# Decoder step kernel: samples' steps and heads' last decays spread once for all groups, and each group's token norms spread through memory

## The chip, the cores and the metric

The kernel runs on one core of one Trainium2 chip. The metric is the device time of one execution in microseconds (us). Engines are named as the profile names them: PE is the matmul engine (PEld its weight loads), DVE the vector engine, ACT the scalar engine, POOL the GpSimd engine, SP the engine that issues most DMAs. A tile has up to 128 partitions (rows); `ps` is the accumulator memory of eight banks that PE writes, all other tiles named here lie in the on-chip buffer.

## The reference, cut to what matters

One step of a decoder layer for 512 prompt tokens and 8 sample tokens (T = 520). The change touches only the SSD branch (a Mamba-2 layer with 8 groups of 4 heads):

```python
dt = softplus(dt_raw + dt_bias)                    # a step for each token and head
A = -exp(a_log)                                    # a rate for each head
# prompt, in 4 chunks of 128 tokens
a_cum = cumsum(dt_c * A, axis=2)
h_new = (h * exp(ak[:, -1])[..., None, None]       # the chunk's last decay, per head
         + einsum('blgn,blgr,blgrp->bgrpn', Bk, exp(ak[:, -1:] - ak), xk))
# samples, one token each
h = h * exp(dtt * A)[..., None, None] + einsum('bgrp,bgn,bgr->bgrpn', xt, Bt, dtt)
# after both: one norm for each token and group of 256 channels
yg = yg * rsqrt(mean(yg * yg, axis=-1, keepdims=True) + EPS)
```

Everything is float32.

## The kernel before

The kernel is one program with an instruction list written by hand for each engine; semaphores order the engines against each other. It opens with the input norm and the projections of the indexer, then sparse attention, then the SSD branch, then the merge and the feed-forward layer. The SSD stage takes from about 366 to 940 us of the trace. It is a loop over the eight groups 0 to 7: group 0 and group 7 stand as straight code, groups 1 to 6 are one loop body. Group numbers below count from 0.

PE's order in a group g (function `group` of the PE block) is written out. D(0) to D(5) are six projection tiles for group g + 1 (in group 7 for the gates that follow), 32 matmul instructions each at line L445; they stand between the steps so that PE has work while others prepare the next step:

- D(0) first half, `step_aux`, D(0) second half, `step_norm` of group g - 1 (sums of squares, L473), D(1);
- `spread_norm` (L481, L482) of group g - 1, then `step_turn` (transposes L969, L974), D(2);
- `step_decode` (L986, copies the samples' B and C rows to all partitions), D(3), `step_cb` (L994), and from there the chunks of the recurrence (`step_a` L1003, `step_y` L1016 to L1022) between pieces of D(4) and D(5).

`step_aux` transposes small tiles and, at L947, L948 and L952, multiplies the selector tile `gs` by the rows of steps and decays, so that each partition gets the values of its head: `dts` (the samples' steps), `dAs` (the samples' decays) and `alast`, `ealast` (the last decay of each chunk and its exponential). ACT copies them out of `ps` (L1427 to L1433).

The norm of group g - 1 is finished inside group g: POOL adds the two tiles of squares (L2113), PE sums over partitions (L473), ACT takes roots (`root_norm`, L489, after loading another function table), DVE inverts (`recip_norm`, L495, into `rt`: 128 partitions by 4 columns and 8 by 1), PE spreads the 520 values over all partitions (`spread_norm`), ACT copies them into `rbg` (`copy_norm`, L499, L500), and DVE multiplies (`norm`, L1778). 

DVE's order in a group is: 12 convolution steps (L1795), a small difference for the decays (L1799), four gate products (L1802, called silu below; each waits for ACT's tanh, L1440), `recip_norm`, one step of a top-k search (`top`, lines L1756 to L1765: a maximum, its index, its removal), `norm` of group g - 1, then xdt (L1813), L1819, two more `top` steps, and from L1832 the samples' recurrence, whose last read of `ps` frees `step_cb` on PE. POOL's samples' convolution (L2125 to L2135) frees the first tanh; then POOL decays the samples' states in two products of 1024 columns (L2140).

SP's order in a group (`group_io`): stores of the convolution state, the next group's convolution state, one 1 MB weight load (it waits for the end of D(1)), the store of the samples' states (waits for DVE), further weights, states, selectors.

## Time and profile before

| quantity | value |
|---|---|
| three timed runs | 1704.91, 1708.19, 1714.98 us |
| their median | 1708.19 us |
| span of the profiled execution | 1706.2 us |
| PE busy | 1613.2 us |
| DVE busy | 945.4 us |
| ACT, POOL busy | 385.8, 217.5 us |
| mean granted clock of PE | 0.962 of full speed |

The span runs from the first to the last instruction of one profiled execution; it lies inside the spread of the timed runs, 2.0 us under their median. A busy share over the whole span mixes stages: the top-k rounds and the SSD groups keep DVE busy nine tenths of the time, while in the feed-forward layer it has half the time free. What a change in the SSD loop is worth has to be read from the groups themselves.

### The profile page before, as it was taken

What the parts mean: (1) busy time and instruction counts of PE and PEld (TensorE: products, weight loads), DVE (VectorE), ACT (ScalarE), POOL (GpSimd) and SP (SyncE); (2) the same over time, 40 slices, a digit from 0 to 9 for tenths busy, and PEclk for the clock granted to TensorE, in tenths of its full rate; (3) what the DMA queues carried; (4) which work ended last, traced back from release to release, by engine and by line L of the source; (5) the groups of instructions that cost most, each with busy time, mean ns of one, the idle gap of its engine ahead of it and who ended that gap; (6) DMA issues with size and microseconds to landing.
All of it is one profiled execution on the core that took longest, in us unless ns stands there. A gap on an engine that the chain in (4) does not pass through costs nothing. (4 is left out here: it accounts for less than half of the span.)

```text
span 1706.2 us, 21557 instructions
## 1 busy us (share of the span) xinstructions
PE 1613.2 (95%) x8115; PEld 1362.1 (80%) x8115; DVE 945.4 (55%) x1570; ACT 385.8 (23%) x851; POOL 217.5 (13%) x224
## 2 busy tenths in 40 slices
PE   6998998899999899998998999999989999999997
PEld 5886786787877778777886888888858888888885
DVE  3313886349898898989987100012465555555332
ACT  3113316322243432434333011000111101110002
POOL 1000110022231322313222150000000000000000
PEclk7999999999999999999988999899979999999998
DMA  6111114123133131331212443212212232312211
GB/s 205 50 37 51 37 50 114 39 83 100 54 90 98 56 96 45 94 99 32 85 46 74 145 130 99 75 52 77 86 59 75 74 99 75 99 44 68 74 62 50
DMA packets 153489, 131.21 MB, mean 77 GB/s; under 512 B 11410, under 2 KB 149938, under 8 KB 153410
## 3 DMA queue, kind: packets, MB, share of 16 engines
q1 hardware_dynamic: 150610, 121.93, 23.7%
q0 software_dynamic: 2816, 8.39, 1.7%
q8 instruction: 46, 0.75, 0.2%
q14 instruction: 17, 0.14, 0.0%
HBM read 117.26 MB, written 13.27 MB: 77 GB/s over the span
## 5 line engine op out<-in xcount | busy, mean ns | idle before, releaser
L445 PE MATMUL ps<-xn,ring 128*128 128x260 f32 (+1 forms) x2752 | 637.5, 389 | 5.9 <-ACT work L1303 1.9
L445 PEld LDWEIGHTS ps<-xn,ring 128*128 128x128 f32 (+1 forms) x2752 | 522.8, 192 | 91.9 <-ACT work L1303 2.3
L445 PE MATMUL ps<-ssm_o,ring 128*128 128x260 f32 x512 | 114.6, 386 | 0.0
L445 PEld LDWEIGHTS ps<-ssm_o,ring 128*128 128x128 f32 x512 | 98.2, 192 | 15.3
L1166 PE MATMUL ps<-uT,ring 128*128 128x260 f32 x352 | 85.0, 385 | 0.0
L2146 POOL TENSOR_TENSOR ring<-ring 128x512 f32<-128x512 f32 x32 | 40.5, 1267 | 333.6 <-ACT ring L1409 333.6
L1166 PEld LDWEIGHTS ps<-uT,ring 128*128 128x128 f32 x352 | 67.5, 192 | 10.6
L1756 DVE MAX8 work<-work 8x8 f32<-8x2049 f32 x32 | 72.8, 2275 | 0.7
L1761 DVE FIND_INDEX8 dix<-work 8x8 uint32<-8x2049 f32 x32 | 72.8, 2274 | 0.0
L1763 DVE MATCH_REPLACE8 work<-work 8x2049 f32<-8x2049 f32 x32 | 72.5, 2267 | 0.0
L1894 DVE SCALAR_TENSOR_TENSOR work<-work 128x520 f32<-128x520 f32 x8 | 5.6, 700 | 118.7 <-ACT work L1499 118.7
L1795 DVE SCALAR_TENSOR_TENSOR work<-work 128x512 f32<-128x512 f32 x96 | 67.0, 768 | 7.3 <-ACT work L1419 7.3
L2007 DVE TENSOR_TENSOR work<-ps,work 128x260 f32<-128x260 f32 x30 | 12.9, 429 | 90.8 <-PE ps L1166 90.8
L445 PE MATMUL ps<-uT,ring 128*128 128x260 f32 x256 | 58.8, 392 | 0.4 <-DVE uT L1944 0.4
L445 PEld LDWEIGHTS ps<-uT,ring 128*128 128x128 f32 x256 | 49.9, 196 | 8.5 <-DVE uT L1944 0.5
L1545 ACT ACTIVATE work<-ps 128x260 f32<-128x260 f32 x30 | 11.6, 388 | 194.7 <-PE ps L1166 194.7
L1405 ACT ACTIVATE ring<-ps,work 128x128 f32<-128x128 f32 x128 | 36.6, 368 | 79.2 <-PE ps L1003 79.2
L1983 DVE SCALAR_TENSOR_TENSOR work<-work 128x520 f32<-128x520 f32 x8 | 5.6, 700 | 83.3 <-ACT work L1535 83.3
L1540 ACT ACTIVATE work<-ps 128x260 f32<-128x260 f32 x30 | 11.6, 388 | 175.2 <-PE ps L1182 88.6
L1379 ACT ACTIVATE work<-ps 128x520 f32<-128x520 f32 x32 | 18.2, 594 | 129.5 <-PE ps L445 129.5
L1182 PE MATMUL ps<-xn,ring 128*128 128x260 f32 x176 | 45.2, 398 | 1.9 <-DVE xn L528 1.6
L1166 PE MATMUL ps<-uT,work 128*128 128x260 f32 x176 | 45.2, 398 | 1.7 <-DVE uT L1976 1.7
(380 smaller groups left out, 2550.6 us busy)
## 6 DMA issues: line engine op xcount, KB each, us to landing
ring<-in_w_in SPq DMA_DIRECT2D x34, 1024.0 KB, 5.3
ring<-in_w_ffn_gate SPq DMA_DIRECT2D x11, 1024.0 KB, 5.3
ring<-in_w_ffn_up SPq DMA_DIRECT2D x11, 1024.0 KB, 5.3
ring<-in_w_in SPq DMA_DIRECT2D x16, 512.0 KB, 5.4
work<-in_state_ssm SPq DMA_DIRECT2D x16, 512.0 KB, 6.3
out<-work SPq DMA_DIRECT2D x16, 512.0 KB, 4.0
ring<-in_w_ssm_br SPq DMA_DIRECT2D x8, 1024.0 KB, 7.9
ring<-in_w_attn_br SPq DMA_DIRECT2D x4, 1024.0 KB, 7.8
```

What stands on the lines that cost most here:

```text
L445: mm = pe.matmul(ps[0:m, 2 * pair + h, 0:TH], lhs[k], rhs[k][:, h * TH:(h + 1) * TH], start=(k == 0), stop=(k == len(lhs) - 1))
L1166: mm = pe.matmul(ps[:, banks(q)[bank], 0:TH], lhs[m], rhs[m], start=start and m == 0, stop=stop and m == len(lhs) - 1, skip_group_check=True)
L1182: mm = pe.matmul(ps[:, banks(q)[0], 0:TH], a[0][m], b[0][m], start=m == 0, stop=False, skip_group_check=True)
L1379: act.activation(two(raw[:, i, 3:T + 3]), tile_out(i % 2), ACT.Copy).then_inc(S("dense_read"), 1)
L1405: act.activation(M2[:, c % 2, r * P:(r + 1) * P], abc[:, r * P:(r + 1) * P], ACT.Relu, scale=-1.0, bias=atg[:, c, r:r + 1]).then_inc(S("E_ ...
L1540: act.activation(out[0][:, TH:T], ps[:, banks(q)[0], 0:TH], ACT.Copy).then_inc(S("s1_copied"), 1)
L1756: v.max(best, row).then_inc(S("dtop_max"), 1)
L1761: v.max_index(dix[:], best, row).then_inc(S("dtop_index"), 1)
L1763: v.match_replace(row, best, row, -3.3e38).then_inc(S("dtop_cut"), 1)
L1795: v.scalar_tensor_tensor(xc[:, i, 0:SEQ], raw[:, i, t:t + SEQ], cw[:, 5 * i + t:5 * i + t + 1], xc[:, i, 0:SEQ], ALU.mult, ALU.add).then_i ...
L2007: v.tensor_tensor(out[0][:, TH:T], ps[:, banks(q)[1], 0:TH], out[0][:, TH:T], ALU.add).then_inc(S("combined"), 1)
L2146: g.tensor_tensor(m, m, CBm[:, c:c + 1, :].broadcast_to((P, 4, P)), ALU.mult).then_inc(S("M_ready"), 1)
```

## The change

Two things, both in the SSD branch.

First, the values that each group picked out of the steps and decays with its selectors are now made once, before the attention stage. DVE builds a parity tile and a pair mask from the identity and masks the samples' steps, the samples' summed decays and the last decays of the chunks by head; PE spreads each of the three with one matmul (32 rows, 128 columns); ACT copies or exponentiates them into `dts_all`, `dAs_all`, `alast_all` and `ealast_all`. The eight selector matmuls of `step_aux` and ACT's four small copies go from every group. The selector tile shrinks from 768 to 512 columns.

Second, in groups 1 to 7 the norms of group g - 1 are spread by DMA: SP stores `rt` to a row of 520 values in device memory (512 single values, then 8) and loads that row back to all 128 partitions as `rbg`. PE's `spread_norm` and ACT's `copy_norm` go from these groups; the spreading after the last group stays. With it, ACT takes the roots ahead of the tanhs, DVE inverts ahead of the four silu products, and DVE's `norm` moves behind `top` steps 1 and 2, next to the samples' recurrence.

```diff
@@ PE, opening @@
+            pe.wait_ge(S("vector_mark"), GIDX_READY)
+            pe.matmul(ps[:, 6, P:2 * P], parity, dt_by_pair, start=True, stop=True)
+            pe.matmul(ps[:, 6, 2 * P:3 * P], parity, da_by_pair, start=True, stop=True)
+            pe.matmul(ps[:, 6, 3 * P:4 * P], ones[0:32, :], a_by_head, start=True, stop=True).then_inc(S("tensor_mark"), 1)
@@ ACT, opening @@
+            act.activation(by(dts_all), ps[:, 6, P:2 * P], ACT.Copy)
+            act.activation(by(dAs_all), ps[:, 6, 2 * P:3 * P], ACT.Exp)
+            act.activation(by(alast_all), ps[:, 6, 3 * P:4 * P], ACT.Copy)
+            act.activation(by(ealast_all), ps[:, 6, 3 * P:4 * P], ACT.Exp).then_inc(S("tok_copied"), 1)
@@ PE, step_aux @@
-                pe.wait_ge(S("gs_in"), 16 * g + 16)
-                for j in range(2):
-                    sel = gs[:, 512 + j * P:512 + (j + 1) * P]
-                    pe.matmul(ps[:, 4, 96 + NB * j:96 + NB * (j + 1)], sel, dtT[0:32, SEQ:T], start=True, stop=True)
-                    pe.matmul(ps[:, 4, 112 + NB * j:112 + NB * (j + 1)], sel, acT[0:32, SEQ:T], start=True, stop=True)
-                for r in range(4):
-                    mm = pe.matmul(ps[:, 4, 384 + 4 * r:388 + 4 * r], gs[:, r * P:(r + 1) * P], acT[0:32, P - 1:SEQ:P],
-                                   start=True, stop=True)
@@ PE, step_turn and group @@
                 if prev:
-                    pe.wait_ge(S("norm_copied"), 2 * g + 2)
+                    pe.wait_ge(S("norm_root"), 2 * g + 2)
...
                 D(1)
-                if prev:
-                    spread_norm(pe, g)
                 step_turn(g, prev)
@@ ACT, group @@
-                act.activation(alast.rearrange("p r c -> p (r c)"), ps[:, 4, 384:400], ACT.Copy).then_inc(S("alast"), 1)
-                act.activation(ealast.rearrange("p r c -> p (r c)"), ps[:, 4, 384:400], ACT.Exp).then_inc(S("alast"), 1)
-                act.activation(dts, ps[:, 4, 96:112].rearrange("p (i c) -> p i c", c=NB), ACT.Copy).then_inc(S("dts_ready"), 1)
-                act.activation(dAs, ps[:, 4, 112:128].rearrange("p (i c) -> p i c", c=NB), ACT.Exp).then_inc(S("aux_read"), 1)
+                act.activation(sct, ps[:, 4, 0:96].rearrange("p (i c) -> p i c", c=24), ACT.Copy).then_inc(S("sct_ready"), 1)
+                if prev:
+                    root_norm(act, g, 256, 32 * g - 32)
...
-                if prev:
-                    root_norm(act, g, 256)
...
-                if prev:
-                    copy_norm(act, g, rbg)
@@ SP @@
+            def spread_norm_rows(g):
+                sp.wait_ge(S("norm_recip"), 2 * g + 2)
+                with nc.allow_non_contiguous_dma(reason="one value per token"):
+                    sp.dma_start(norm_row[0, 0:SEQ].rearrange("(b p) -> p b", p=P), rt[:, 0:4]).then_inc(S("norm_stored"), 16)
+                    sp.dma_start(norm_row[0, SEQ:T].rearrange("(p o) -> p o", o=1), rt[0:NB, 4:5]).then_inc(S("norm_stored"), 16)
+                sp.wait_ge(S("norm_stored"), 32 * g)
+                sp.dma_start(rbg, norm_row[0].partition_broadcast(P)).then_inc(S("norm_in"), 16)
...
                 next(ws, None)
+                if prev:
+                    spread_norm_rows(g)
                 store_state(g)
```

The first `next(ws, None)` above is the 1 MB weight load; the store of the samples' states stands behind the new steps.

DVE in group 7 (straight code; the loop body reads the same), from the small difference to the samples' recurrence. Before:

```order
327 L1799 TENSOR_TENSOR work<-work 128x16 [waits alast]
328 L1802 SCALAR_TENSOR_TENSOR work<-work 128x520 [waits th_ready] x4
329 L495 RECIPROCAL rt<-rt 128x4 [waits norm_root]
330 L495 RECIPROCAL rt<-rt 8x1
331 L1756 MAX work<-work 8x8 [waits dtop_cut]
332 L1778 SCALAR_TENSOR_TENSOR ssm_o<-work,cwg 128x520 [waits norm_copied]
333 L1778 SCALAR_TENSOR_TENSOR ssm_o<-work,cwg 128x520
334 L1813 TENSOR_TENSOR xdt<-ps,work 128x512 [waits turned]
```

The same place now:

```order
339 L1833 TENSOR_TENSOR work<-alast_all,work 128x16
340 L504 RECIPROCAL rt<-rt 128x4 [waits norm_root]
341 L504 RECIPROCAL rt<-rt 8x1
342 L1839 SCALAR_TENSOR_TENSOR work<-work 128x520 [waits th_ready] x4
343 L1787 MAX work<-work 8x8 [waits dtop_cut]
344 L1845 TENSOR_TENSOR xdt<-ps,work 128x512 [waits turned]
345 L1845 TENSOR_TENSOR xdt<-ps,work 128x512
346 L1851 TENSOR_TENSOR ring<-xdt,work 128x1024 [waits xdt_ready,wexp_ready]
347 L1792 MAX_INDEX dix<-work 8x8 [waits dtop_max,dtop_kept]
348 L1794 MATCH_REPLACE work<-work 8x2049
349 L1796 CAST work<-dix 8x8 [waits dtop_index]
350 L1813 SCALAR_TENSOR_TENSOR ssm_o<-work,cwg 128x520 [waits norm_in]
```

The inversions stand ahead of the four silu products, and the two products of `norm` (L1778, now L1813) have gone from behind the maximum to behind the third `top` step, where they wait for the loaded row.

PE in group 7, from the end of D(1) to D(2). Before:

```order
483 L481 MATMUL ps<-cst,rt 128x128 [waits norm_recip]
484 L481 MATMUL ps<-cst,rt 128x128 x3
485 L482 MATMUL ps<-cst,rt 128x8
486 L969 MATMUL ps<-cst,work 128x128 [waits silu_done,ctok_ready]
488 L974 MATMUL ps<-cst,work 128x128 [waits norm_copied]
```

The same place now:

```order
470 L988 MATMUL ps<-cst,work 128x128 [waits silu_done,ctok_ready]
471 L988 MATMUL ps<-cst,work 128x128 x3
472 L993 MATMUL ps<-cst,work 128x128 [waits norm_root]
473 L993 MATMUL ps<-cst,work 128x128 x7
```

What PE waits for first after D(1) is the third silu product, where it was DVE's inverted roots.

ACT in the loop body, from the small copy to the first tanh. Now:

```order
191 L1451 ISA [waits aux_done]
192 L1452 ACTIVATE ring<-ps 128x256 [waits sout_out]
193 L1453 ACTIVATE work<-ps 128x96
194 L496 ISA [waits norm_summed]
195 L498 ACT_TABLE_LOAD
196 L498 ACTIVATE rt<-ps,eps 128x4 [waits norm_stored]
197 L498 ACTIVATE rt<-ps,eps 8x1
198 L1457 ISA
199 L1462 ACT_TABLE_LOAD [waits dconv_done]
200 L1462 ACTIVATE work<-work 128x520 [waits conv_done]
```

The roots and their table load stood behind the tanhs before (L489), and the load back stood in the first chunk (L1407); now both loads stand ahead of the first tanh, the second behind the wait for POOL's samples' convolution.

## Rows read from the trace of the kernel before

**Rows 1.** Page, first part: busy us (share of the span) xinstructions of each engine.

```profile
PE 1613.2 (95%) x8115; PEld 1362.1 (80%) x8115; DVE 945.4 (55%) x1570; ACT 385.8 (23%) x851; POOL 217.5 (13%) x224
```

**Rows 2.** Windows: length, busy of PE, PEld, DVE, ACT, POOL, then PE's clock, DMA.

```profile
508.90:580.00 71.10, 66.63 (x387) 56.09 (x386) 64.44 (x77) 25.09 (x57) 19.23 (x19) 0.98 0.28 78
...
592.00:594.00 2.00, 2.00 (x11) 1.89 (x10) 1.39 (x3) 0.38 (x2) 0.00 (x0) 0.50 0.00 0
```

**Rows 3.** Waits of PE, 508 to 579 us (group 2): total, times, longest.

```profile
PE ps L481 <- DVE rt L495: 3.1, 1, 3.1
```

**Rows 4.** Waits of DVE in the same stretch.

```profile
DVE ring L1832 <- PE ps L986: 1.5, 1, 1.5
DVE rt L495 <- ACT rt L489: 1.1, 1, 1.1
DVE ssm_o L1778 <- ACT work L500: 0.9, 1, 0.9
```

**Rows 5.** Waits of DVE, 437 to 508 us (group 1).

```profile
DVE ring L1832 <- PE ps L986: 1.1, 1, 1.1
...
DVE ssm_o L1778 <- ACT work L500: 0.3, 1, 0.3
```

**Rows 6.** Waits of DVE, 865 to 936 us (group 7).

```profile
DVE ring L1832 <- PE ps L986: 3.6, 1, 3.6
```

**Rows 7.** Timeline, group 2, PE in `step_aux`: start, us, instruction.

```profile
501.32 0.38 PE L947 MATMUL ps<-work,gs 32*128 32x8 f32 x2
...
502.24 0.40 PE L950 MATMUL ps<-cst,ring 24*128 24x24 f32 x4
...
502.49 1.03 PE L952 MATMUL ps<-work,gs 32*128 32x4 f32 x8
```

**Rows 8.** Timeline, group 2, from D(1) to `step_cb`.

```profile
508.23 7.28 PE L445 MATMUL ps<-xn,ring 128*128 128x260 f32 x32
...
510.45 4.75 POOL L2140 TENSOR_TENSOR work<-work 128x1024 f32<-128x1024 f32 x2
510.58 1.16 ACT L1440 ACTIVATE work<-work 128x520 f32<-128x520 f32 x2 [4.74 <-POOL work L2135]
510.97 1.86 DVE L1799 TENSOR_TENSOR work<-work 128x16 f32<-128x16 f32 x1
512.76 3.61 DVE L1802 SCALAR_TENSOR_TENSOR work<-work 128x520 f32<-128x520 f32 x3
...
516.52 0.70 DVE L1802 SCALAR_TENSOR_TENSOR work<-work 128x520 f32<-128x520 f32 x1 [0.15 <-ACT work L1440]
516.61 1.28 ACT L489 ACT_TABLE_LOAD   x1
...
518.61 1.57 PE L481 MATMUL ps<-cst,rt 128*128 128x128 f32 x8 [3.09 <-DVE rt L495]
...
520.63 1.11 PE L969 MATMUL ps<-cst,work 128*128 128x128 f32 x4
...
531.93 1.23 DVE L1832 TENSOR_TENSOR ring<-ps,work 128x1024 f32<-128x1024 f32 x1 [1.51 <-PE ps L986]
...
540.90 1.16 PE L994 MATMUL ps<-work 128*128 128x128 f32 x8 [0.20 <-DVE ring L1843]
```

**Rows 9.** DMA issues: what, queue, count, KB each, median us from issue to landing.

```profile
uT<-in_w_ffn_down SPq DMA_DIRECT2D x2, 768.0 KB, 9.6
...
gs<-in_head_selectors SPq DMA_DIRECT2D x8, 96.0 KB, 5.1
ring<-in_w_in SPq DMA_DIRECT2D x2, 256.0 KB, 3.5
...
decode_scores<-work SPq DMA_DIRECT2D x1, 64.0 KB, 3.0
```

**Rows 10.** Timeline: DVE in the opening; PE's selector matmuls in group 2.

```profile
103.89 0.17 DVE L1639 SCALAR_TENSOR_TENSOR gidx<-ps,cst 128x16 uint32<-128x16 f32 x1 [43.15 <-PE ps L839]
...
541.99 1.15 PE L1003 MATMUL ps<-work,gs 32*128 32x128 f32 x8
```

More of the change, by code:

```diff
@@ L102, in build @@
         cst = sb("cst", [P, NK])
-        gs_all = sb("gs", [P, GSEL])
+        gs_all = sb("gs", [P, 512])
         gs = gs_all[0:32]
+        dts_all = sb("dts_all", [P, 16, NB])
+        dAs_all = sb("dAs_all", [P, 16, NB])
+        alast_all = sb("alast_all", [P, 32, 4])
+        ealast_all = sb("ealast_all", [P, 32, 4])
         vec = sb("vec", [P, 96])
@@ L184, in build @@
         sqsum = spz
+        parity, pair_of = gs_all[0:32, 0:P], gs_all[0:32, P:P + 16]
+        dt_by_pair, da_by_pair = gs_all[0:32, 144:272], gs_all[0:32, 272:400]
+        a_by_head = smp[0:32, 0:P]
         kvtok, o2 = O(0, 5, 512)
@@ L483, in spread_norm, with root_norm @@
                       start=True, stop=True).then_inc(S("norm_spread"), 1)
-        def root_norm(act, e, n):
+        def root_norm(act, e, n, stored=None):
             act.wait_ge(S("norm_summed"), e + 1)
+            if stored is not None:
+                act.wait_ge(S("norm_stored"), stored)
             for rows, cols in ((P, slice(0, 4)), (NB, slice(4, 5))):
@@ L495, in recip_norm, with copy_norm @@
                 v.reciprocal(rt[0:rows, cols], rt[0:rows, cols]).then_inc(S("norm_recip"), 1)
-        def copy_norm(act, e, out):
-            act.wait_ge(S("norm_spread"), e + 1)
+        def copy_norm(act, n, out):
+            act.wait_ge(S("norm_spread"), n + 1)
             act.activation(out[:, 0:SEQ], ps[:, 7, :], ACT.Copy).then_inc(S("norm_copied"), 1)
@@ L525, in rms_dve @@
             recip_norm(v, e)
-            v.wait_ge(S("norm_copied"), 2 * e + 2)
+            v.wait_ge(S("norm_copied"), 2 * (i and i + 1) + 2)
             for k in range(KT):
@@ L642, in _, with group_io @@
                 pass
-            def group_io(g, more, last=False):
+            def spread_norm_rows(g):
[5 more added lines that the diff above has]
+                sp.dma_start(rbg, norm_row[0].partition_broadcast(P)).then_inc(S("norm_in"), 16)
+            def group_io(g, prev, more, last=False):
                 store_conv(g)
@@ L679, in _ @@
             sp.dma_start(pgb32[:], page_table.rearrange("b n -> (b n)").partition_broadcast(P)).then_inc(S("pgb_in"), 16)
-            group_io(NG - 1, False, last=True)
+            group_io(NG - 1, True, False, last=True)
             load_sbr(0, (N_SBR + 2, N_SBR + 4))
@@ L1636, in _ @@
                                      0.0, ALU.mult, ALU.add).then_inc(S("a_summed"), 1)
+            for j in range(2):
+                chain(v.tensor_reduce(parity[:, 64 * j:64 * j + 1], ident[0:32, j:32:2], AX.X, ALU.add))
+            chain(v.tensor_reduce(pair_of, ident[0:32, 0:32].rearrange("p (j o) -> p j o", o=2), AX.X, ALU.add))
+            for j in range(2):
+                chain(v.tensor_copy(parity[:, 64 * j + 1:64 * j + 64], parity[:, 64 * j:64 * j + 1].broadcast_to((32, 63))))
+            v.wait_ge(S("a_summed"), 4)
+            for rows, out in ((dtT, dt_by_pair), (acT, da_by_pair)):
+                v.tensor_tensor(out.rearrange("p (j b) -> p j b", b=NB),
+                                rows[0:32, SEQ:T].unsqueeze(1).broadcast_to((32, 16, NB)),
+                                pair_of.unsqueeze(2).broadcast_to((32, 16, NB)), ALU.mult)
+            v.tensor_tensor(a_by_head.rearrange("p (h c) -> p h c", c=4),
+                            acT[0:32, P - 1:SEQ:P].unsqueeze(1).broadcast_to((32, 32, 4)),
+                            ident[0:32, 0:32].unsqueeze(2).broadcast_to((32, 32, 4)), ALU.mult).then_inc(S("vector_mark"), 1)
             v.wait_ge(S("tensor_mark"), PAGES_SPREAD)
@@ L1773, in z_gate, with norm @@
                     v.scalar_tensor_tensor(z, thz[:, j, :], 1.0, z, ALU.add, ALU.mult).then_inc(S("z_ready"), 1)
-            def norm(g):
-                v.wait_ge(S("norm_copied"), 2 * g + 4)
+            def norm(g, last=False):
+                if last:
+                    v.wait_ge(S("norm_copied"), 4)
+                else:
+                    v.wait_ge(S("norm_in"), 16 * g + 16)
                 for j in range(2):
@@ L1803, in group @@
                                            ALU.mult).then_inc(S("silu_done"), 1)
-                if prev:
-                    recip_norm(v, g)
-                    top(g, 0)
-                    norm(g - 1)
-                else:
-                    top(g, 0)
+                top(g, 0)
                 v.wait_ge(S("turned"), g + 1)
@@ L1822, in group @@
                 top(g, 1, 2)
+                if prev:
+                    norm(g - 1)
                 v.wait_ge(S("silu_done"), 4 * g + 4)
-                v.wait_ge(S("dts_ready"), g + 1)
-                v.tensor_tensor(xdts, xc[:, 0:2, SEQ:T], dts, ALU.mult).then_inc(S("xdts_ready"), 1)
+                v.tensor_tensor(xdts, xc[:, 0:2, SEQ:T], dts_all[:, bass.ds(2 * g, 2), :], ALU.mult).then_inc(S("xdts_ready"), 1)
                 v.wait_ge(S("xdts_ready"), g + 1)
@@ L1885, in _ @@
             recip_norm(v, NG)
-            norm(NG - 1)
+            norm(NG - 1, last=True)
             def gated(it, *js):
```

59 lines of the change are left out of this document (34 added, 25 removed).

## The prediction

> **What bounds the kernel now.** I read the page's first part, then windows of one group length, the waits of PE and DVE in single groups, and the timeline of group 2. The page makes PE look like the only bound: busy 95% of the span [rows 1]. In the SSD loop that is half the truth. In a window of 71.1 us, about one group, PE is busy 66.6 us and DVE 64.4 [rows 2]: two engines with little slack, and the question is which of them sets the pace where the change acts. The timeline answers it at three points. PE ends D(1) at 508.23 + 7.28 = 515.5 and idles 3.1 us until DVE's inverted roots let L481 start [rows 3, 8]. DVE idles 3.5 us between its last silu product and the samples' recurrence L1832: 1.1 for the roots, 0.9 for the spread norms, 1.5 for PE's L986 [rows 4]. And at L994 PE waits 0.20 us for DVE's recurrence [rows 8]: from there to the end of the group PE follows DVE, whose top-k steps and state updates leave almost no gap. So the length of a group is DVE's chain, and its loose part is those 3.5 us, all spent on the detour of the norm through ACT, DVE, PE and ACT.
>
> **Selectors, once.** In each of eight groups PE loses L947 and L948 (501.32 to 502.24, 0.9 us) and L952 (1.0 us) [rows 7]: 1.9 us a group, 15 us of PE time. But these stand ahead of D(1), and after D(1) PE waits anyway. It will reach `step_turn` at about 515.5 - 1.9 = 513.6 in group 2's clock and find the silu products not done. I count this at nothing in groups 1 to 7; the cover is PE's own wait, and if that wait were gone the 1.9 us would be a gain. Group 0 has no norm to spread; bounds -0.4 (the lock term below) to +1.9, taken as 0.
>
> The opening pays three matmuls of 32 rows and 128 columns. Eight instructions of that shape take 1.15 us [rows 10], and one matmul is two instructions, so six take 0.85 us, in a stretch where PE runs without gaps: -0.85. DVE's new masks stand in front of L1639, ahead of which DVE idles 43 us [rows 10]: nothing. ACT's four copies and a table load (1.28, as in [rows 8]) end long before the next projection tile needs ACT: nothing.
>
> **The norm's detour.** PE loses `spread_norm`, 518.61 to 520.63, 2.0 us, in groups 1 to 7. `step_turn` then waits for the third silu product. That one ended at 512.76 + 3.61 = 516.4; the transposes started at 520.63 [rows 8]. So PE can start some 4 us earlier, if the silu products come no later.
>
> They come a little later. L1799, a product of 16 columns, took 1.86 us and three silu products 3.61, while POOL ran two products from 510.45 to 515.20 [rows 8]: each engine stood still while the other was served, and one silu product slipped in between POOL's two. The inversions now stand in that gap. If POOL's second product gets in first, all three silu products follow its end instead of two of them: one product, 0.70, minus what they wait anyway. I take 0.4 us later, between 0 and 0.7; POOL's start, put back by one small copy because ACT now copies `sout` ahead of POOL's input, still falls inside DVE's last convolution step and moves nothing. The Trainium skill, page "SBUF — State Buffer", section "Who interferes with whom", says that a DVE instruction with two SBUF inputs and a GpSimd one that reads SBUF exclude each other for a whole instruction, first come first served, and that one with a single input does not take part. By that rule the inversions leave the gap to POOL and the later order holds; the 1.86 us for 16 columns agree with it.
>
> ACT's roots and table loads go ahead of the tanhs. The reload stands behind the wait for POOL's convolution, so the first tanh moves from 510.58 to about 511.9 and ends at 512.5; the first silu product could not start before 512.76 anyway. Counted at nothing, with 0.3 us of cover; beyond that it costs one for one.
>
> Now the samples' recurrence L1832, at 531.93 before. By DVE: last silu product ended at 517.2; from there 14.7 us, less 3.5 idle, less 0.2 for the inversions that have moved = 11.0; 517.2 + 0.4 + 11.0 = 528.6. By PE: the transposes follow the third silu product, 516.4 + 0.4 = 516.8, and took 11.3 us from L969 to L1832: 528.1. PE's clock adds to that: after the idle stretch the granted clock falls to 0.50 for a while (592 to 594 us, in group 3) [rows 2], the lower of its two levels, 1.2 GHz; part of that stretch fell on L481 and now falls on the transposes and D(2), some 0.5 us, giving 528.6 to 528.7. The two meet. I take 3.2 us a group, bounds 2.6 (clock and lock both at their worst) and 3.7 (neither). Past L1832 the order of PE against DVE is as before, so the gain is carried to the next group.
>
> Groups 2 to 6: 5 x 3.2 = 16.0. Group 1 has only 1.1 + 1.1 + 0.3 = 2.5 us of such waits [rows 4, 5] and gives 2.3. In group 7 DVE waits 3.6 us for PE [rows 6] and PE's own savings count; 3.2, bounds 2 and 5. Sum: 21.5 - 0.85 = 20.6 us.
>
> **The row through memory** has to hide. SP issues the 1 MB weights when D(1) ends (513.6 now), then the two stores, about 514.1. DVE reaches `norm` after the third `top` step, at 528.6 less 1.6 for its two products and a small one = 527.0: 12.9 us for two hops. The trace has no store of single values. Lower bound: the selectors, queued right behind a 1 MB load, landed 5.1 us after issue, and a 256 KB load 3.5 [rows 9]: 8.6 us. With the finest-grained store of the trace, the decode scores at 3.0 us, on top of the queue instead of inside it: 11.6. Upper bound: twice the slowest landing of the trace, 9.6 [rows 9]: 19.2. Hardly any weight traffic is in flight then, so I take 9 to 11.6: hidden, with 1 to 4 us left. SP is held about as long; behind it is the state store, which waits for the recurrence anyway.
>
> **Rivals.** (1) *The row is late.* The Trainium skill, page "DMA: Bandwidth & Descriptors", section "Specifications", says that transfers under 512 bytes make the DMA engine read, modify and write; here 520 pieces of four bytes go to neighbouring addresses. Worked out from the rows: each us beyond 12.9 holds DVE in `norm`, and with it the recurrence, by one us in seven groups. At 14.5 us half the gain is gone (within 0.5%); at 16 us it is zero; at 19.2 us it is 7 x 6.3 = 44 us against 20.6, slower: 1731. For it: no row shows such a store. Against: the margin. (2) *Silu products later by a whole POOL product,* 1.9 us more (half of 4.75, less its wait): the third starts `step_turn` late, 3.2 - 1.5 = 1.7 us a group, 11 us in all: 1697. (3) *PE is the bound after all,* as the page suggests: 8 x 1.9 + 7 x 2.0 + 7 x 3.1 of waits (the wait of group 2 for all, an upper bound) - 0.85 = 50 us, 1658. Against it stands DVE's chain, which has no more than 3.5 us a group to give. (4) *The clock* falls for longer because PE now waits for the silu products (513.6 to 516.9, 3.3 us, where it waited 3.1): inside the bounds above.
>
> **How the numbers follow.** From the span 1706.2 the sum gives 1685.6; the median of the three runs is 2.0 above the span, so 1687.6, called 1688. 0.5% is 8.5 us, about what a measurement of this kernel can tell from no change. Forecast 0.66; rival 2 0.14; rival 3 0.05; rival 1 0.15, half of it slower, half within 0.5%. Faster 0.84, same 0.09, slower 0.07. The range goes from all bounds at their best (2.5 + 5 x 3.7 + 5 + 1.9 - 0.85 = 27 us, 1681) with a little of rival 3, 1679, to rival 2 with a us of lateness, 1698.
>
> **What would show it.** In groups 2 to 6 the distance from one group's small difference (L1799, now L1833) to the next falls by about 3.2 us; DVE's waits at the roots, at `norm` and at L1832 (now L1865) are gone or under 0.5 us; PE's wait after D(1) is still about 3 us, now for the silu products; L1833 and the silu products still show POOL's stalls; the row lands 9 to 12 us after its first store and `norm` does not wait. A wait of DVE on `norm_in` would make rival 1 right; from the start of L1799 to the end of the third silu product were 5.4 us [rows 8], and over 6.5 would point to rival 2.

## The result, and the profile of the changed kernel

| kernel | median of the runs, us | ratio to the kernel before (95% interval) |
|---|---|---|
| before, 19 runs | 1710.01 (1704.91 to 1716.53) | 1 |
| changed, 19 runs | 1720.27 (1713.07 to 1727.33) | 1.0052 (1.0036 to 1.0067) |

The change costs half a per cent, 10 us by the medians, where 20 us of gain were forecast. The profiled execution has a span of 1719.4 us (before 1706.2) and a mean granted clock of 0.951 (before 0.962). What runs behind the last small difference (the last group included) took 828.6 to 843.0 us in the profiles of the versions below, at granted clocks of 0.951 to 0.971, so a few us between two versions are read here from the loop, from the first group's small difference to the last one's: 493.7 us before, 508.7 in the changed kernel. Below, the changed kernel's line numbers are used: L1833 is the small difference, L1839 the silu products, L1813 `norm`, L1865 the first read of the samples' recurrence, L1876 its last, L988 and L993 `step_turn`, L1005 `step_decode`, L1013 `step_cb`, L1024 `step_a`, L452 the projection tiles.

The page's first part answers to [rows 1]; PE and DVE do what the change says, they work less:

```profile
PE 1603.9 (93%) x7923; PEld 1355.5 (79%) x7923; DVE 933.6 (54%) x1578; ACT 374.4 (22%) x806; POOL 213.7 (12%) x224
```

The windows are one group long, groups 2 and 3, from one small difference to the next (columns as in [rows 2]; the last three are the granted clock, the DMA share and GB/s):

```profile
509.85:586.28 76.43, 68.00 (x362) 56.83 (x361) 63.00 (x77) 24.02 (x51) 18.83 (x19) 0.91 0.30 76
586.28:661.48 75.20, 66.40 (x362) 55.32 (x361) 62.90 (x78) 24.02 (x51) 18.83 (x19) 0.93 0.29 77
```

A group of the kernel before takes 71.3 us (L1799 at 510.97, then 582.29, 653.61, 724.98, 796.47 and 868.05). Groups 2 to 5 now take 75 to 76 us, although they hold less work; group 6, the only one of the loop body without a 1 MB load in front of the stores, takes 69.5. The waits of group 3 answer to [rows 3, 4] (at each line what waited and for what, then total us, times, longest):

```profile
PE ps L1013 <- DVE ring L1876: 4.3, 1, 4.3
DVE work L1892 <- PE ps L1043: 4.0, 3, 2.5
PE ps L988 <- DVE work L1839: 3.3, 1, 3.3
DVE ssm_o L1813 <- DMA work<-norm_row: 3.0, 1, 3.0
DVE work L1839 <- ACT work L1462: 2.0, 2, 1.9
...
DVE ring L1881 <- PE ps L1013: 0.9, 1, 0.9
```

DVE waits 3.0 us for the row in memory (15.2 us in groups 1 to 5 together; in group 1 it is 2.9, none in groups 6 and 7). That is the wait of rival 1. But three lines beside it weren't in the forecast: PE waits 4.3 us at `step_cb` for DVE, and later DVE waits 0.9 and 4.0 us for PE (of the 4.0, 0.8 stands in each of groups 1 to 6). The timeline shows why. SP's queue in group 3 (start, us, instruction; the load of the row is issued when both stores have landed), then DVE around it, with POOL's product and ACT's table load, and then PE, which answer to [rows 8]:

```profile
589.12 0.40 SPq L435 DMA_DIRECT2D ring<-in_w_in  x1
589.64 0.50 SPq L659 DMA_DIRECT2D norm_row<-rt  x1
590.18 0.40 SPq L660 DMA_DIRECT2D norm_row<-rt  x1
600.08 0.34 SPq L662 DMA_DIRECT2D work<-norm_row  x1
```

```profile
586.28 0.21 DVE L1833 TENSOR_TENSOR work<-alast_all,work 128x16 f32<-128x16 f32 x1
...
586.42 3.75 POOL L2175 TENSOR_TENSOR work<-work,dAs_all 128x1024 f32<-128x1024 f32 x2
586.54 1.28 ACT L1462 ACT_TABLE_LOAD   x1 [3.02 <-POOL work L2170]
...
588.50 2.83 DVE L1839 SCALAR_TENSOR_TENSOR work<-work 128x520 f32<-128x520 f32 x2 [1.88 <-ACT work L1462]
591.49 1.31 DVE L1839 SCALAR_TENSOR_TENSOR work<-work 128x520 f32<-128x520 f32 x2 [0.15 <-ACT work L1462]
...
605.09 1.43 DVE L1813 SCALAR_TENSOR_TENSOR ssm_o<-work,cwg 128x520 f32 x2 [2.98 <-DMA work<-norm_row]
...
606.73 1.23 DVE L1865 TENSOR_TENSOR ring<-ps,work 128x1024 f32<-128x1024 f32 x1
```

```profile
592.24 0.66 PE L988 MATMUL ps<-cst,work 128*128 128x128 f32 x4 [3.31 <-DVE work L1839]
592.73 1.04 PE L993 MATMUL ps<-cst,work 128*128 128x128 f32 x8
593.61 7.18 PE L452 MATMUL ps<-xn,ring 128*128 128x260 f32 x32
600.62 3.73 PE L1005 MATMUL ps<-cst,work 128*128 128x128 f32 x32
604.19 7.18 PE L452 MATMUL ps<-xn,ring 128*128 128x260 f32 x32
615.69 2.07 PE L1013 MATMUL ps<-work 128*128 128x128 f32 x8 [4.32 <-DVE ring L1876]
617.70 2.07 PE L1024 MATMUL ps<-work,gs 32*128 32x128 f32 x8
619.70 6.24 PE L452 MATMUL ps<-xn,ring 128*128 128x260 f32 x16
625.87 1.15 PE L1024 MATMUL ps<-work,gs 32*128 32x128 f32 x8
626.95 3.77 PE L452 MATMUL ps<-xn,ring 128*128 128x260 f32 x16
```

Read from the top: the stores need 10.4 us (589.64 to 600.08) and the load the rest, so `norm` starts 15.45 us after the first store, where 12.9 were to be had. PE has its tiles done at 611.4 and idles until DVE's late recurrence frees `step_cb`. Then PE itself is slow: L1013 takes 2.07 us where the same eight instructions took 1.16 [rows 8], `step_a` 2.07 where its next occurrence takes 1.15, and sixteen instructions of D(4) 6.24 where the next sixteen take 3.77. The granted clock says so (windows of that stretch and of the one after it):

```profile
615.80:625.80 10.00, 10.00 (x32) 8.13 (x32) 8.83 (x9) 2.15 (x6) 1.26 (x1) 0.55 0.93 233
626.00:630.00 4.00, 4.00 (x22) 3.50 (x23) 3.83 (x3) 2.15 (x6) 0.72 (x1) 1.00 0.00 0
```

PE had idled 4.3 us, then came ten microseconds mostly at the lower of its two levels (1.2 GHz), then again the upper one (2.4 GHz).

### The profile page after: what moved, and what is told of

Same layout as the page of the kernel before. It is cut to its first block and busy times, and to the rows that moved or that the text cites. A ratio compares the mean times of both kernels' runs of the same rounds, so it can differ in the third digit from the quotient of the medians.

```text
span 1719.4 us, 21208 instructions
## 1 busy us (share of the span) xinstructions
PE 1603.9 (93%) x7923; PEld 1355.5 (79%) x7923; DVE 933.6 (54%) x1578; ACT 374.4 (22%) x806; POOL 213.7 (12%) x224
## 5 line engine op out<-in xcount | busy, mean ns | idle before, releaser
L452 PE MATMUL ps<-xn,ring 128*128 128x260 f32 (+1 forms) x2752 | 646.2, 393 | 5.8 <-ACT work L1322 1.9
L452 PEld LDWEIGHTS ps<-xn,ring 128*128 128x128 f32 (+1 forms) x2752 | 529.6, 195 | 93.8 <-issue 3.2
L452 PE MATMUL ps<-ssm_o,ring 128*128 128x260 f32 x512 | 116.6, 391 | 0.0
L452 PEld LDWEIGHTS ps<-ssm_o,ring 128*128 128x128 f32 x512 | 99.9, 196 | 15.7
L1185 PEld LDWEIGHTS ps<-uT,ring 128*128 128x128 f32 x352 | 67.8, 193 | 10.5
L2042 DVE TENSOR_TENSOR work<-ps,work 128x260 f32<-128x260 f32 x30 | 12.9, 429 | 91.0 <-PE ps L1185 91.0
L452 PE MATMUL ps<-uT,ring 128*128 128x260 f32 x256 | 59.1, 394 | 0.4 <-DVE uT L1979 0.4
L452 PEld LDWEIGHTS ps<-uT,ring 128*128 128x128 f32 x256 | 50.2, 197 | 8.5 <-DVE uT L1979 0.5
L1563 ACT ACTIVATE work<-ps 128x260 f32<-128x260 f32 x30 | 11.6, 387 | 194.9 <-PE ps L1185 194.9
L1558 ACT ACTIVATE work<-ps 128x260 f32<-128x260 f32 x30 | 11.6, 387 | 175.6 <-PE ps L1201 88.9
L1185 PE MATMUL ps<-ssm_o,ring 128*128 128x260 f32 x200 | 46.8, 383 | 0.0
```

Source lines behind the costliest of these rows:

```text
L452: mm = pe.matmul(ps[0:m, 2 * pair + h, 0:TH], lhs[k], rhs[k][:, h * TH:(h + 1) * TH], start=(k == 0), stop=(k == len(lhs) - 1))
L1185: mm = pe.matmul(ps[:, banks(q)[bank], 0:TH], lhs[m], rhs[m], start=start and m == 0, stop=stop and m == len(lhs) - 1, skip_group_check=True)
```

## Experiments

Two theories were set against each other. A: the row comes too late, and the lower clock follows from it. B: the loss lies ahead of `norm`, in the silu products and PE's wait after D(1). Ratios are to the kernel before, run on the same chip in the same comparison.

**Moving the consumer back.**

```diff
                 top(g, 1, 2)
-                if prev:
-                    norm(g - 1)
...
                 v.tensor_tensor(CBm, ...).then_inc(S("CBm_ready"), 1)
+                if prev:
+                    norm(g - 1)
                 top(g, 3, 4, 5, 6, 7, 8)
```

> The changed kernel with one move: DVE's `norm` (L1813) goes from ahead of the samples' recurrence to behind the masked product L1881, some 14 us further back, so that the row may take 25 us. Theory A (the row is late, and PE's half clock after the stall follows from it): the waits of 2.5 to 3.9 us in groups 1 to 5 go, PE no longer waits at `step_cb` (4.3 us in group 3), the distance from one small difference to the next falls from 75 us to 67 to 68 in groups 2 to 5, and the time is 1684 to 1693 us. Theory B (the loss lies ahead of `norm`, in the silu products held back by the function-table load and in PE's idle stretch after D(1)): these are untouched, the distances stay over 73 us and the time between 1713 and 1722.

Measured: 1707.18 us, ratio 0.9961 (0.9947 to 0.9975). Both theories miss. The wait for the row and the 4.3 us at `step_cb` are gone as A says, but a group takes 71.7 us, not 67 to 68. Group 3 of this run, PE then DVE:

```profile
588.71 1.12 PE L988 MATMUL ps<-cst,work 128*128 128x128 f32 x4 [3.30 <-DVE work L1839]
589.61 1.91 PE L993 MATMUL ps<-cst,work 128*128 128x128 f32 x8
591.32 8.72 PE L452 MATMUL ps<-xn,ring 128*128 128x260 f32 x32
...
629.63 0.45 PE L1037 MATMUL ps<-ring,xdt 128*64 128x128 f32 x4 [2.07 <-DVE work L1890]
```

```profile
601.86 1.22 DVE L1863 TENSOR_TENSOR ring<-ps,work 128x1024 f32<-128x1024 f32 x1 [3.01 <-PE ps L1005]
```

The stretch at the lower clock now lies behind PE's wait for the silu products (transposes 1.91 us, where the changed kernel had 1.04; D(2) 8.72, where it had 7.18), and DVE waits 3.0 us for PE where it had waited 3.0 us for the row. And there is a new wait of PE, 2.07 us in the chunks, since `norm` now delays DVE's read of the state. So this run alone couldn't tell whether memory still had a part; the next ones do.

**Issuing the stores earlier; and no memory at all.** First, SP's stores ahead of the weights:

```diff
+                if prev:
+                    spread_norm_rows(g)      # the two stores only
                 next(ws, None)               # 1 MB of weights
                 if prev:
-                    spread_norm_rows(g)
+                    load_norm_rows(g)        # wait for the stores, load the row
```

> The changed kernel with the two stores of the row issued ahead of the 1 MB weight load instead of behind it; the load of the row stays behind the weights. In group 3 the stores then go out at about 587.0 instead of 589.6. Theory A1 (the weights ahead in the queue cost the stores some 2 us, as groups 6 and 7 without weights suggest: 8.7 and 9.1 us against 10.4 to 11.6): the row load is issued at about 596, lands by 601, and `norm`, reached at 602.1, waits under 0.5 us: 1686 to 1697 us. Theory A2 (the single values themselves take 10 to 11 us whatever is ahead, and the weights now run beside them): the load goes out at 597.5 to 598, the wait falls from 3 us to about 0.5 to 1.5, and the time is 1695 to 1708. Theory B: no change, 1715 to 1722.

Second, the changed kernel with the spreading given back to PE:

```diff
                 D(1)
+                if prev:
+                    spread_norm(pe, g)
                 step_turn(g, prev)
... ACT, behind the tanhs
+                if prev:
+                    copy_norm(act, g, rbg)
```

> The changed kernel without the row in memory: roots ahead of the tanhs, inverses ahead of the silu products and `norm` behind the third `top` step stay, but PE spreads the inverses (five matmuls after D(1)) and ACT copies them behind the last tanh. Theory A: PE ends D(1) at 588.9 in group 3, the inverses are ready at 586.6, so the 2.0 us of matmuls fall into PE's wait for the silu products (to 592.2); `norm` waits for nothing, L1865 starts 17.5 us after the small difference instead of 20.5, and the time is 1684 to 1693 us. Theory B: the group is as long as in the changed kernel, 1713 to 1722. If ACT's copy comes late (behind the fourth tanh, at about 593), PE's second half of the transposes waits up to 0.5 us a group: the upper end, 1693.

Measured: 1693.36 us, ratio 0.9881 (0.9854 to 0.9908), and 1693.04 us, ratio 0.9882 (0.9858 to 0.9906): both 1.2% faster than the kernel before, 20 us, which is the gain that was forecast. Their groups last 68.5 us in most places. Stores ahead of the weights took 9.5 to 11.0 us until the load's issue in groups 2, 3, 4 and 5. The time lies in A1's range, but A2 is the better account of the stores' price, and the row is still late by a little. A row of its group 3:

```profile
596.04 1.43 DVE L1818 SCALAR_TENSOR_TENSOR ssm_o<-work,cwg 128x520 f32 x2 [0.72 <-DMA work<-norm_row]
```

With 0.7 us of wait instead of 3.0 the group is 68.65 us long instead of 75.2: 6.5 us for 2.3 us of lateness. Nearly all of the rest are DVE's waits for PE, which were 0.9 and 4.0 us in the changed kernel and are 0.8 us in all here: 4.1 us. That is about what the lower clock added to PE in group 3 of the changed kernel: (2.07 - 1.16) + (2.07 - 1.15) + (6.24 - 3.77) = 4.3. Group 1 of this run shows the same once more: there the row is 1.4 us late, PE idles 2.8 us at `step_cb` and runs slow behind it, and the group takes 72.6 us. B has fallen: the wait of the silu products (1.9 us) and PE's wait for them (3.3 us) are the same in the version with early stores.

**The first half of the change alone.** PE, ACT and DVE as before, without the selectors in each group:

```diff
-                pe.wait_ge(S("gs_in"), 16 * g + 16)
-                for j in range(2): ...        # 4 selector matmuls, samples
...
-                for r in range(4): ...        # 4 selector matmuls, last decays
```

> The kernel before with the first half of the change alone: values of all groups spread once, the eight selector matmuls and four small copies gone from each group; roots, inverses, spreading by PE and `norm` as before. By the prediction's account the 1.9 us of PE time a group only lengthen PE's wait for the inverses (3.1 us to about 5): 1705 to 1712 us, no change, with L1865 again 20 to 21 us after the small difference. If PE set the pace of these groups: 8 x 1.9 = 15 us less, 1695. If the longer idle stretch lowers PE's clock further: 1712 to 1718.

Measured: 1715.71 us, ratio 1.0020 (1.0004 to 1.0035): no gain, by its interval slightly slower; the loop takes 499.1 us, 5.4 more than before. PE in group 3:

```profile
591.13 2.08 PE L488 MATMUL ps<-cst,rt 128*128 128x128 f32 x8 [5.09 <-DVE rt L502]
...
593.66 1.11 PE L975 MATMUL ps<-cst,work 128*128 128x128 f32 x4
594.57 1.53 PE L980 MATMUL ps<-cst,work 128*128 128x128 f32 x8
```

The 1.9 us of PE's work became 2.0 us more of PE's wait (3.1 us before [rows 3], 5.1 now), as the prediction has it, and behind the longer wait L488 takes 2.08 us, where it took 1.57 in group 2 before [rows 8] and takes 1.05 when it runs at the upper level.

**What makes the stores slow.** The same store in 128 pieces of 16 bytes instead of 512 of 4:

```diff
-  norm_row[0, 0:SEQ].rearrange("(b p) -> p b", p=P), rt[:, 0:4]
+  norm_row[0, 0:SEQ].rearrange("(p b) -> p b", b=4), rt[:, 0:4]
```

> The changed kernel with the large store of the row in 128 pieces of 16 bytes (the four values of a partition side by side) instead of 512 of 4 bytes; the load is as before, so the tokens of a row stand in another order and the prompt's outputs of the SSD branch are scaled by other tokens' norms. Theory P (the number of pieces is the price): the stores, 10.4 to 11.6 us from their issue to the load's issue in groups 1 to 5, fall to 4 to 7 us, `norm` no longer waits and the time is 1688 to 1698 us, as with the stores ahead of the weights. Theory F (a fixed price of a small store behind a 1 MB load and of the way back to SP): 9 us or more are left, `norm` waits 1 us or more, 1710 to 1722.

Measured: 1693.17 us, ratio 0.9891 (0.9860 to 0.9922): the time is theory P's, and so are the stores; whether its reason holds, the number of pieces, comes below. SP's queue in group 3:

```profile
579.63 0.49 SPq L659 DMA_DIRECT2D norm_row<-rt  x1
580.16 0.33 SPq L660 DMA_DIRECT2D norm_row<-rt  x1
584.66 0.33 SPq L662 DMA_DIRECT2D work<-norm_row  x1
```

From the first store to the load 5.0 us, 10.4 with 512 pieces; in groups 6 and 7, without weights in front, 2.1 and 1.6 us against 8.7 and 9.1 in the changed kernel. So the finer cut costs 5.4 to 7.5 us, and a 1 MB load in front some 3 us with the wide pieces, 1 to 3 with the narrow ones. DVE no longer waits for the row.

The two layouts differ in three things at once, the number of the pieces, their size and their order in memory. The number isn't the price by itself: the kernel before stores the decode scores, 64 KB, in pieces of eight values (L575), 2048 pieces of 32 bytes, and that store landed 3.0 us after its issue [rows 9]. The trace's count in these 3 us (255.6 to 258.6 us, all packets of all queues):

```profile
DMA packets 2064, 0.07 MB, mean 22 GB/s; under 512 B 2064, under 2 KB 2064, under 8 KB 2064
```

Four times as many pieces took a third of the time of the 512 with nothing ahead (8.7 to 9.1 us), so what costs is that the pieces are single values, or the order in which these lie in memory; which of the two wasn't tested. The trace also shows where the time is not. In group 3 of the changed kernel the DMA engines are idle for the last 6 us before the load's issue at 600.08 (the last two figures are the DMA share and GB/s):

```profile
594.00:600.00 6.00, 6.00 (x29) 5.20 (x29) 5.90 (x8) 0.40 (x1) 0.00 (x0) 1.00 0.00 0
```

With the wide pieces they are idle for 0.8 us there. So the additional time is neither bandwidth nor a queue of weights: it passes between the last transfer that the profile records and the signal that SP waits for. What happens in it stays open.

A repaired form of the change, in which `norm` reads these rows with a step of four:

```diff
+  v.scalar_tensor_tensor(out_blocks, y_blocks, w, rbg[:, 0:SEQ].rearrange("p (q b) -> p b q", b=4), ...)
+  v.scalar_tensor_tensor(out_samples, y_samples, w, rbg[:, SEQ:T], ...)
```

> The changed kernel with the large store in 128 pieces of 16 bytes, and `norm` reading the row's 512 prompt values with a step of four, so that each token gets its own norm; the eight samples get a small product of their own (two more DVE instructions of 0.2 us a group). As with the 128 pieces before (1693 us), plus 7 x 0.4 = 2.8 us where these are on the path: 1692 to 1698. If reading with a step of 16 bytes slows DVE's product (0.7 us each): 7 x 2 x 0.7 = 10 us more, 1700 to 1708.

Measured: 1699.59 us over a wide spread (1685.14 to 1702.14), ratio 0.9918 (0.9888 to 0.9948), between the two forecasts. The profiled execution is the fastest of the seven; its groups take 68.9 to 69.7 us, its loop 480.9 against 477.6 with the wide pieces alone. `norm` in group 3:

```profile
592.49 1.14 DVE L1819 SCALAR_TENSOR_TENSOR ssm_o<-work,cwg 128x512 f32 x1
593.56 0.21 DVE L1822 SCALAR_TENSOR_TENSOR ssm_o<-work,cwg 128x8 f32 x1
```

The small products took the 0.2 us that were expected. And the read with a step of four is slow: 1.14 us for 512 columns, where the product of 520 without a step takes 0.74. With both, `norm` takes 2.5 us instead of 1.4, but the loop grows by only 3.3 us in six groups, since DVE's wait for PE at the recurrence (0.8 us in group 3 with the wide pieces) covers a part.

**Does the lower clock cost time by itself?** The changed kernel with PE kept busy in its new idle stretch:

```diff
             def step_cb(g):
+                if not isinstance(g, int):
+                    pe.wait_ge(S("B_used"), 2 * g + 2)
+                    for c in range(8):
+                        pe.matmul(ps[:, 6, 0:256], ident, xn[:, c, 0:256], start=True, stop=True)
                 pe.wait_ge(S("C_used"), 2 * g + 2)
```

> The changed kernel with eight additional matmuls (128 rows, 256 columns, result not used) on PE in groups 1 to 6, between D(3) and `step_cb`, where PE idles up to 4.3 us in groups 1 to 5 because the late row holds DVE; nothing else moves. Theory K (the row's lateness costs twice: the wait itself, and the lower clock of PE behind its idle stretch, which made `step_cb` and `step_a` 2.07 us instead of 1.16 and half of D(4) 6.24 instead of 3.77): the idle stretch shrinks under 1 us, these instructions run at the upper level, DVE's waits for L1043 and L1013 shrink, groups 2 to 5 fall from 75 us to 71 to 72, and the time to 1700 to 1712 although PE has more to do. If the clock costs nothing on the path: 1718 to 1726 (group 6, which has no such idle stretch, pays up to 3.5 us).

Measured: 1704.24 us, ratio 0.9949 (0.9925 to 0.9973), faster than the kernel before although PE does 3.6 us more in six groups. Group 3 of this run:

```profile
609.84 3.62 PE L1014 MATMUL ps<-xn,cst 128*128 128x256 f32 x16
613.29 1.05 PE L1017 MATMUL ps<-work 128*128 128x128 f32 x8
614.28 1.15 PE L1028 MATMUL ps<-work,gs 32*128 32x128 f32 x8
615.36 3.77 PE L452 MATMUL ps<-xn,ring 128*128 128x260 f32 x16
```

Behind the filling matmuls everything runs at the upper level, as theory K has it. Groups 2 to 5 take 70.6 to 72.7 us (the expectation said 71 to 72). A caution: the low stretch didn't vanish from the group. In group 3 it came behind PE's wait for the silu products instead (transposes 1.91, D(2) 8.87 us), where DVE waits for the row anyway (1.75 us there), so it cost less. Groups 2 and 4 have no low stretch (the last three figures are the clock, the DMA share and GB/s):

```profile
511.42:581.98 70.56, 65.56 (x378) 54.94 (x377) 62.76 (x78) 24.02 (x51) 18.85 (x19) 1.00 0.31 82
```

DVE waits 2.6 us for the row in this group, which is 2.7 us longer than a group with neither a late row nor a low stretch (67.8, next run): at the upper level lateness costs one for one. Adding work to PE saved 1% against the changed kernel. That it is also faster than the kernel before isn't seen in the loop, 495.6 us in the profiled execution, one of the slower ones, against 493.7.

The same at the other place, in the version with PE's spreading: four matmuls behind `spread_norm`.

> The version that spreads the inverses by PE, with four additional matmuls (256 columns, result not used) behind the spreading, in PE's remaining wait of 2.1 us for the silu products in groups 1 to 7. If the lower clock behind that wait (the transposes L980 1.78 us and D(2) 8.22 instead of about 1.0 and 7.2) is what makes DVE wait 0.9 us for PE's L992: that wait goes, 3 to 6 us in all, 1687 to 1690. If the clock falls there whatever PE does: 1692 to 1697.

Measured: 1689.87 us, ratio 0.9862 (0.9830 to 0.9895). A group without a low stretch, by its window, is 67.84 us long, against 68.5 with one behind the spreading:

```profile
508.64:576.48 67.84, 65.33 (x380) 54.64 (x379) 62.66 (x77) 24.60 (x53) 18.85 (x19) 1.00 0.29 81
```

The intervals of the two versions overlap; the 0.7 us a group is the profile's, not the timer's. And two of the six groups still have a low stretch, now behind `step_cb`, and take 69.5, so the loop is only 1.0 us shorter (476.8 against 477.8).

**The order alone.** The kernel before, selectors and PE's spreading included, with the new order only:

```diff
... ACT
+                if prev:
+                    root_norm(act, g, 256)        # ahead of the tanhs
... DVE
+                if prev:
+                    recip_norm(v, g)              # ahead of the silu products
...
                 top(g, 1, 2)
+                if prev:
+                    norm(g - 1)
```

> The kernel before with the new order alone (roots ahead of the tanhs, inverses ahead of the silu products, `norm` behind the third `top` step, ACT's copies of the spread norms right behind the tanhs); selectors stay in every group and PE spreads the norms. Theory O (the whole gain is the order; the selectors' 1.9 us a group fall into PE's wait for the silu products, 2.1 us without them): 1690 to 1698 us, within 5 us of the version without selectors (1693), PE's wait after the spreading near 0.2 us. If PE then sets the pace: up to 8 x 1.9 = 15 us more, 1700 to 1708.

Measured: 1691.76 us, ratio 0.9883 (0.9851 to 0.9916), the same as without selectors (0.9882); the loop takes 476.3 us, without selectors 477.8. The whole gain is the order; neither the selectors nor the memory bring any of it. PE in group 3:

```profile
586.27 1.05 PE L481 MATMUL ps<-cst,rt 128*128 128x128 f32 x8
...
587.57 0.66 PE L969 MATMUL ps<-cst,work 128*128 128x128 f32 x4
588.39 1.09 PE L974 MATMUL ps<-cst,work 128*128 128x128 f32 x8 [0.17 <-ACT work L500]
```

The selectors and the spreading fill almost exactly the time that PE would have waited, and none of these instructions runs slow (a low stretch comes elsewhere in the group).

**Why the late consumer gave little.** `norm` at its late place, with PE's spreading (no row in memory at all):

> The version that spreads the inverses by PE, with `norm` behind the masked product as in the run that moved it there, so that no row and no late landing is involved. It tells why that move gave back only 10 us of 25. Theory G (place: ahead of the recurrence DVE waits for PE anyway, so the 1.4 us of `norm` are nearly free there, and behind it they are on the path of DVE's chain, which has no gap from there to the group's end): 1702 to 1709 us, groups 70.5 to 72 us long, DVE waits 2 to 3 us for L992. If the stores still cost something there in the other run (SP, memory): within 3 us of 1693.

Measured: 1705.43 us, ratio 0.9960 (0.9938 to 0.9983), as with the row (0.9961). So nothing of that loss was memory. Theory G has the time right and a part of the mechanism: two groups have no low stretch and take 69.0 us, 1.2 us more than such a group with `norm` at the earlier place (67.8), and DVE waits 0.5 us for L992 in them, not 2 to 3. The other groups take up to 73.9, and that is the clock. PE now waits 2.1 us in the chunks for DVE's late read of the state; in the group of 73.9 us the low stretch comes just there (window; the clock is the third figure from the end), and DVE waits 6.4 us for L1030 in the chunks (0.8 in a group of 69.0):

```profile
696.20:706.00 9.80, 9.80 (x27) 7.24 (x26) 6.38 (x8) 2.14 (x6) 2.48 (x2) 0.51 0.00 0
```

**The table load.** The version with PE's spreading and one tanh of a single value behind the roots, so that the load back doesn't stand behind the wait for POOL:

```diff
                     root_norm(act, g, 256)
+                    act.activation(warm[:, :], eps[0:1, 0:1], ACT.Tanh).then_inc(S("warm"), 1)
+                    act.wait_ge(S("warm"), g)
```

> The version that spreads the inverses by PE, with one additional tanh of a single value on ACT right behind the roots, so that the function table is loaded back (1.28 us) before ACT waits for POOL's convolution and not behind that wait. Theory T (the load stands on the way to the first silu product): the silu products' wait of 1.9 us falls to 0.6, the third of them ends 0.5 to 1.2 us earlier after the small difference (less what POOL's product takes back from DVE), and 7 groups give 3 to 8 us: 1685 to 1690 against 1693. If DVE and POOL then only stall each other for longer, as in the kernel before: within 2 us of 1693.

Measured: 1687.91 us, ratio 0.9857 (0.9832 to 0.9882), 5 us less by the medians, though the intervals overlap. The loop doesn't show these 5 us: it takes 477.0 us, without the early tanh 477.8. The silu products' wait falls from 1.88 to 0.60 us, as expected, but beside POOL's product they then take longer (4.57 us for three of them), and the third ends only 0.4 us earlier after the small difference:

```profile
578.59 4.57 DVE L1830 SCALAR_TENSOR_TENSOR work<-work 128x520 f32<-128x520 f32 x3 [0.60 <-ACT work L1454]
```

Together with two filling matmuls:

> The two additions that each made the version with spreading by PE faster, together: the early tanh of one value and two filling matmuls behind the spreading (the wait there is shorter by now). If the table load and PE's lower clock are separate costs: 1684 to 1687 us. If both gains are the same stretch of time (PE's wait for the third silu product): 1686 to 1690, no better than the early tanh alone (1688).

Measured: 1686.02 us, ratio 0.9851 (0.9823 to 0.9878), the fastest of all by its median, 24 us under the kernel before. It can't be told apart from either addition alone, and its loop, 475.8 us, is 1.9 us shorter than without both. More than these one to two us of the profile isn't shown for the two additions.

## Why the prediction was wrong, point by point

- **What bounds the groups: right.** Without the late row the groups are 2.8 us shorter (71.3 to 68.5; forecast 3.2), and the time falls by 1.1 to 1.2% in four versions (early stores, PE's spreading, 128 pieces, the order alone), 19 to 20 us of 1710; the sum had 20.6. In the profiles groups 1 to 6 give 15.9 us with PE's spreading, where the sum had 18.3 for them. In group 7 DVE's wait for PE at the recurrence, 3.6 us [rows 6], is 0.9 in the changed kernel. PE's 95% never was the bound, and rival 3 has nothing for it.
- **Selectors counted at nothing: right on the path,** and slightly wrong on the clock. Alone they cost 0.2%; PE's longer wait was followed by slower instructions, and that these are the cost is likely but was not tested by itself; with the new order they can stay or go without a difference. The opening's 0.85 us can't be seen in any of this. DVE's new masks changed its wait ahead of L1639 (now L1670) from 43.15 [rows 10] to 41.46 us: hidden, as said.
- **The silu products: nearly right in size, for another reason.** 0.4 us later was forecast, from POOL and DVE excluding each other; they ended 5.9 us after the small difference started, 5.4 before, so 0.5. But L1833 took 0.21 us, not 1.86: POOL's product, which had started before L1799 [rows 8], now starts 0.14 us after L1833, and L1833 and the inversions pass. The delay is ACT's function-table load behind the wait for POOL's convolution (L1839 waits 1.88 us), which the prediction had counted at nothing with 0.3 us of cover. Rival 2 (over 6.5 us) didn't happen.
- **The row through memory: the step that failed.** The two hops were put at 8.6 to 11.6 us, with 12.9 to be had. They took 15.45: 10.4 for the stores, and 5.0 for the load and its wait. The bound of 19.2 held it, but the value was taken from the near end, from the decode scores' store of 64 KB at 3.0 us, whose 2048 pieces have 32 bytes. What has no row there, as the prediction itself says, is a store of single values laid out like this, and that was the price: with pieces of 16 bytes the stores took 5.0. The page "DMA: Bandwidth & Descriptors" of the Trainium skill, section "Specifications", which sets a limit of 512 bytes, pointed the right way. But that limit doesn't explain the size: pieces of 16 bytes lie under it too, and took 1.6 to 2.1 us until the load's issue without weights in front, where 512 pieces of 4 bytes took 8.7 to 9.1; whether any of them were read, modified and written, no run shows.
- **Rival 1, given 0.15, is what happened,** and it was priced too low. At one us of loss for one us of lateness, 2.55 us in seven groups leave a gain of 3 us. Two things were different. Only groups 1 to 5 were late. And in groups 2 to 5 each wait came with a second one: PE, which has nothing else to do at `step_cb`, idled 4.3 us (group 3), and the next ten microseconds ran at a granted clock of 0.55. In group 3 the lateness of 2.3 us beyond that of the early stores cost 6.5. One for one is right for the wait itself, as the filled groups at the upper level show (2.6 us late, 2.7 longer); the term that was missing is PE's clock behind it.
- **Rival 4, "the clock falls for longer, inside the bounds", was the other misjudged step.** It looked only at the wait after D(1). There the changed kernel's transposes ran at the upper level in group 3 (1.04 us); the low stretch went to the new wait, where DVE follows PE closely. Five kernels with idle stretches at different places show the low stretch at different places; what decides where it falls stays open: in one run groups of 69.0 and 73.9 us had the same waits of PE.

## What to carry to other kernels

A gain by order and a detour through memory that come in one change should be priced, and if possible run, apart: here the order was worth 20 us by itself, and the detour, which freed PE of work that its own wait covered, lost 29. A small store is priced neither by its bytes nor by the number of its pieces: 2 KB in pieces of 4 bytes took four to six times as long as in pieces of 16 when nothing stood ahead, and three times as long as 64 KB in pieces of 32. So lay out values such that each partition writes its own side by side, or let an engine that waits anyway do the spreading. And a new wait of DVE that PE has to follow is to be priced with PE's clock behind it: here 2.3 us cost 6.5.

## What the runs showed of the hardware

A store of 512 values of 4 bytes to device memory, with one of 8 values behind it, held the load that waits for it for 8.7 to 9.1 us in the changed kernel with no weights ahead, one of 128 pieces of 16 bytes for 1.6 to 2.1 us, and one of 2048 pieces of 32 bytes landed in 3.0 us; behind a 1 MB load the long one left the DMA engines idle for 6 us before the signal came. A DVE product that reads one operand with a step of four values took 1.14 us for 512 columns, without a step 0.74 for 520. Work that PE doesn't need can make a kernel faster: 3.6 us of matmuls with unused results in six groups took 1% off the changed kernel, since PE's instructions behind them ran at 2.4 GHz instead of 1.2. Who starts first matters between POOL's product of 1024 columns and DVE's: a 16-column product took 1.86 us when POOL's had started 0.5 us before it, and 0.21 when it started 0.14 us before POOL's.
